# A four-layer hybrid decoder: norm in halves on one table set, recurrence blocks written directly, filler products

## What was changed

- Norm: ScalarE's tables are chosen by hand, with a set that holds both Ln and Exp loaded ahead; the refinement of the root takes three steps for four; the affine store is made in two halves of 512 columns, each announced by itself, and TensorE transposes half by half.
- Recurrence: the products of the levels 64, 32 and 16 are written as small blocks straight into the place of the level-8 product, so that five slices are masked and added for eight; the diagonal's products of both chunks go to a bank of their own.
- Fillers: products whose result nobody reads (ident times 512 columns of the constants) are put ahead of waits in TensorE's program: 13 in a layer, and 7 more behind the experts of the first three layers.

Counts of a semaphore that follow from the halves are left out of the diff below, which is cut to its core.

```diff
@@ -88,6 +88,9 @@
 LEVELS = [64, 32, 16, 8, 4, 2, 1]
 NL = len(LEVELS) + 1
+DIRECT = 3
+NM = NL - DIRECT
+
 def constants():
@@ -109,7 +112,7 @@
         masks.append((block_i == block_j) & (i < mid) & (j >= mid))
     parts["spans"] = np.concatenate(spans + [i > j], 1)
-    parts["masks"] = np.concatenate(masks, 1)
+    parts["masks"] = np.concatenate([sum(masks[:DIRECT + 1])] + masks[DIRECT + 1:], 1)
     parts["ident"] = np.eye(P)
     at, n = {}, 0
     for name, a in parts.items():
@@ -204,8 +207,8 @@
                 if 1 <= h <= HH:
                     f.add(("X", l, h - 1), rot(8), "A")
                     for c in range(TC):
-                        for b in range(2):
-                            f.add(("sc", l, h - 1, c, b), rot(8), "V")
+                        f.add(("sc", l, h - 1, c), rot(8), "V")
+                    f.add(("dg", l, h - 1), rot(8), "V")
                 if h >= 2:
                     f.add(("pv", l, h - 2), rot(8), "V")
         else:
@@ -574,6 +577,11 @@
                 for b in before if isinstance(before, list) else [before] if before else []:
                     pe.wait_ge(*drained(b))
+            def keep_busy(n, bank_no):
+
+                for _ in range(n):
+                    nc.tensor.matmul(psum[:, bank_no, :], ident, const[:, 0:HB], start=True, stop=True)
+
             def transposes(key, parts):
                 free(key)
@@ -587,10 +595,10 @@
                         if c == 0:
                             pe.wait_ge(x_in, 16)
-                    else:
-
-                        pe.wait_ge(x_ready, TC * j + c + 1)
                     for half in range(2):
+                        if j >= 0:
+
+                            pe.wait_ge(x_ready, 2 * (TC * j + c) + half + 1)
                         transposes(("xT", j, c, half), [x[:, c, (4 * half + i) * P:(4 * half + i + 1) * P] for i in range(4)])
             def wait_xT(j, c=TC - 1):
@@ -768,16 +776,25 @@
                         nc.tensor.matmul(bank(key, P), qk[:, g % 2, 0, NL - 1, :], qk[:, g % 2, 1, NL - 1, :],
                                          start=True, stop=True).then_inc(bank_filled, 1)
                         for c in range(TC):
-                            for b in range(2):
-                                key = ("sc", l, g, c, b)
-                                free(key)
-                                for i in range(4):
-                                    if 4 * b + i < NL - 1:
-                                        kk = qq = qk[:, g % 2, c, 4 * b + i, :]
-                                    else:
-                                        kk, qq = kT[:, g, c * P:(c + 1) * P], qT[:, g, c * P:(c + 1) * P]
-                                    last = nc.tensor.matmul(bank(key, P, i * P), kk, qq, start=True, stop=True)
-                                last.then_inc(bank_filled, 1)
+                            key = ("sc", l, g, c)
+                            free(key)
+                            for i in range(DIRECT, NL - 1):
+                                kk = qk[:, g % 2, c, i, :]
+                                nc.tensor.matmul(bank(key, P, (i - DIRECT) * P), kk, kk, start=True, stop=True)
+                            for i, m in enumerate(LEVELS[:DIRECT]):
+                                for b in range(P // (2 * m)):
+                                    at = 2 * m * b
+                                    last = nc.tensor.matmul(psum[at:at + m, FILLS.bank[key], at + m:at + 2 * m],
+                                                            qk[:, g % 2, c, i, at:at + m],
+                                                            qk[:, g % 2, c, i, at + m:at + 2 * m],
+                                                            start=True, stop=True, skip_group_check=True)
+                            last.then_inc(bank_filled, 1)
+                        key = ("dg", l, g)
+                        free(key)
+                        for c in range(TC):
+                            last = nc.tensor.matmul(bank(key, P, c * P), kT[:, g, c * P:(c + 1) * P],
+                                                    qT[:, g, c * P:(c + 1) * P], start=True, stop=True)
+                        last.then_inc(bank_filled, 1)
                     if h >= 2:
                         g = h - 2
                         key = ("pv", l, g)
@@ -826,6 +843,10 @@
                 pe.wait_ge(sems["h_ready"], n + FREE)
                 for u in range(GU):
+                    if u and last_quad and sems is first:
+
+                        pe.wait_ge(sems["xw_ready"], n * 2 + (2 + FREE))
+                        keep_busy(2, 1)
                     if u % (GU // 2) == 0:
                         pe.wait_ge(sems["xw_ready"], n * 2 + (u // (GU // 2) + 1 + FREE))
@@ -904,6 +925,8 @@
                     convolution(l)
                 pe.wait_ge(w_r_in, 32 * (l + 1))
+                free(("xT", 2 * l, 0, 0))
+                keep_busy(3, FILLS.bank["xT", 2 * l, 0, 0])
                 for c in range(TC):
                     x_transposes(2 * l, [c])
                     wait_xT(2 * l, c)
@@ -918,17 +941,24 @@
                 key = ("rank", l)
                 free(key)
+                keep_busy(2, FILLS.bank[key])
                 pe.wait_ge(picked_ready, l + 1)
                 nc.tensor.matmul(bank(key, NE), strict, picked[:, 0, :], start=True, stop=True)
                 nc.tensor.matmul(bank(key, NE, NE), ones, picked[:, 0, :], start=True, stop=False)
                 nc.tensor.matmul(bank(key, NE, NE), strict, picked[:, 1, :], start=False, stop=True)
                 nc.tensor.matmul(bank(key, NE, 2 * NE), ones, picked[:, 0, :], start=True, stop=False)
                 nc.tensor.matmul(bank(key, NE, 2 * NE), ones, picked[:, 1, :], start=False, stop=True).then_inc(bank_filled, 1)
+                keep_busy(2, FILLS.bank["logits", l])
                 free(("moe banks", l))
                 experts(l)
                 runs = more_path(pe, l, runs, experts_more)
                 if l < DEPTH - 1:
-                    x_transposes(2 * l + 1)
+                    free(("xT", 2 * l + 1, 0, 0))
+                    keep_busy(4, FILLS.bank["xT", 2 * l + 1, 0, 0])
+                    x_transposes(2 * l + 1, [0])
+                    free(("xT", 2 * l + 1, 1, 0))
+                    keep_busy(3, FILLS.bank["xT", 2 * l + 1, 1, 0])
+                    x_transposes(2 * l + 1, [1])
         @block.scalar
@@ -973,7 +1003,9 @@
                 act.wait_ge(lfz_ready, j + 1)
                 step(nc.scalar.activation(lf_t, lf_z, ACT.Abs))
                 step(nc.scalar.activation(lf_t, lf_t, ACT.Exp, scale=-1.0))
+                nc.scalar.preload_act_table_set("natural_log")
                 nc.scalar.activation(lf_t, lf_t, ACT.Ln, bias=1.0).then_inc(lfe_ready, 1)
+                nc.scalar.preload_act_table_set("natural_log_exp_and_others")
                 for m in range(4):
                     key = ("q", l, m)
                     act.wait_ge(*filled(key))
@@ -1170,9 +1206,14 @@
                     step(ins)
                     dve.wait_ge(seed_ready, TC * j + c + 1)
-                    refine(rstd[:, c:c + 1], ve[:, c:c + 1], nt[:, c:c + 1])
-                    v.scalar_tensor_tensor(out=x[:, c, :], in0=x[:, c, :], scalar=rstd[:, c:c + 1], in1=affine[:, 1, :],
-                                           op0=ALU.mult, op1=ALU.add).then_inc(x_ready, 1)
+                    y, val, tmp = rstd[:, c:c + 1], ve[:, c:c + 1], nt[:, c:c + 1]
+                    step(v.tensor_scalar(tmp, y, y, val, ALU.mult, ALU.mult))
+                    step(v.tensor_scalar(tmp, tmp, -0.5, 1.5, ALU.mult, ALU.add))
+                    step(v.tensor_tensor(y, y, tmp, ALU.mult))
+                    for h in range(NH):
+                        xh = x[:, c, h * HB:(h + 1) * HB]
+                        v.scalar_tensor_tensor(out=xh, in0=xh, scalar=rstd[:, c:c + 1], in1=affine[:, 1, h * HB:(h + 1) * HB],
+                                               op0=ALU.mult, op1=ALU.add).then_inc(x_ready, 1)
             def attention(l, j):
@@ -1272,13 +1313,19 @@
                         for c in range(TC):
                             dve.wait_ge(sc_ready, TC * g + c)
-                            for b in range(2):
-                                key = ("sc", l, g, c, b)
-                                dve.wait_ge(*filled(key))
-                                v.tensor_tensor(masked[:, 4 * b:4 * b + 4, :], bank(key).rearrange("p (i t) -> p i t", i=4),
-                                                masks.rearrange("p (i t) -> p i t", i=NL)[:, 4 * b:4 * b + 4, :],
-                                                ALU.mult).then_inc(drained_by["V"], 1)
-                            dve.wait_ge(*drained(key))
+                            key = ("sc", l, g, c)
+                            dve.wait_ge(*filled(key))
+                            v.tensor_tensor(masked[:, 0:NM - 1, :], bank(key).rearrange("p (i t) -> p i t", i=NM - 1),
```

(16 more changed lines are left out.)

## What the kernel has to compute

```python
for layer in range(DEPTH):
    kind = layer % N_MIXERS
    ...
    x = layer_norm(DEEPNORM_ALPHA * x + mixed, ln_mix_g[layer], ln_mix_b[layer])
    ffn = hierarchical_moe(x, ...)
    x = layer_norm(DEEPNORM_ALPHA * x + ffn, ln_ffn_g[layer], ln_ffn_b[layer])

# inside hgrn2, per chunk and head
b = jnp.cumsum(gb, axis=-2)
diff = b[:, :, :, None, :] - b[:, :, None, :, :]
decay = jnp.exp(jnp.where(causal[:, :, None], diff, -jnp.inf))
scores = jnp.einsum('bhtk,bhsk,bhtsk->bhts', qb, kb, decay)
```

## Baseline

| what | before |
|---|---|
| median of three runs (lowest to highest) | 1679.04 us (1663.44 to 1679.24) |
| the profiled execution's own time | 1668.56 us |
| its span in the profile | 1666.7 us |
| TensorE matmul busy | 1383.7 us (83%) |
| VectorE busy | 372.7 us (22%) |
| ScalarE busy | 270.5 us (16%) |
| mean granted TensorE clock | 0.927 |
| HBM read | 485.83 MB, 292 GB/s over the span |
| chain that ended last | PE 58%, DMA 27%, DVE 9%, ACT 4%, issue 2% |

### Its profile

How to read it: one execution, slowest core, us unless ns; L and a number is a source line. 1 busy time by engine, 2 the same in 40 slices (tenths; PEclk the granted TensorE clock), 3 DMA queues, 4 the chain that set the end, 5 groups by cost and what they waited for, 6 DMA issues and landing times.

```text
span 1666.7 us, 17463 instructions
## 1 busy us (share of the span) xinstructions
PE 1383.7 (83%) x7400; PEld 768.9 (46%) x7400; DVE 372.7 (22%) x888; ACT 270.5 (16%) x550; POOL 69.9 (4%) x112
## 2 busy tenths in 40 slices
PE   7999797875999969797767998887677999798784
PEld 6765432321564754432324874433226865433231
DVE  0243310003101982210102033111012233311012
ACT  0233111002122331111002001111001133211011
POOL 3100000000001410000000000000001100000000
PEclk9999899897999979899996999998988999899898
DMA  9733399999444007499999643799998443399995
GB/s 330 272 152 151 152 429 427 428 426 426 186 151 152 1 2 276 187 427 428 427 428 401 281 174 128 300 427 427 427 428 340 150 154 152 110 429 427 427 427 249
DMA packets 36579, 488.15 MB, mean 293 GB/s; under 512 B 4369, under 2 KB 4689, under 8 KB 7441
## 3 DMA queue, kind: packets, MB, share of 16 engines
q1 hardware_dynamic: 33248, 476.13, 69.2%
q0 software_dynamic: 3104, 9.36, 1.9%
q10 hardware_dynamic: 144, 1.46, 0.2%
HBM read 485.83 MB, written 1.05 MB: 292 GB/s over the span
## 4 chain that ended last, share of the span: by engine, by line
PE 58%; DMA 27%; DVE 9%; ACT 4%; issue 2%; SPq 0%; DVEq 0%; ACTq 0%
DMA ring<-in_units 15%; PE psum L611 14%; DMA work<-in_units 12%; PE psum L623 8%; PE psum L839 7%; PE psum L641 7%; PE psum L819 6%; PE psum L865 5%; PE psum L871 4%; PE psum L631 1%; PE psum L913 1%; PE psum L581 1%; ACT L965 1%; DVE work L1267 1%; DVE work L1282 1%
## 5 line engine op out<-in xcount | busy, mean ns | idle before, releaser
L839 PE MATMUL psum<-ring,work 128*32 128x512 f32 x1424 | 188.2, 665 | 79.1 <-DMA ring<-in_units 79.1
L611 PE MATMUL psum<-xT,ring 128*128 128x256 f32 x1024 | 229.0, 387 | 4.8 <-DMA ring<-in_units 3.1
L611 PEld LDWEIGHTS psum<-xT,ring 128*128 128x128 f32 x1024 | 198.8, 195 | 34.5 <-issue 6.4
L871 PE MATMUL psum<-work 128*128 128x512 f32 x256 | 128.8, 626 | 49.0 <-DVE work L1410 26.0
L819 PE MATMUL psum<-work,x 128*128 128x128 f32 x1024 | 142.5, 297 | 22.8 <-ACT work L1059 12.7
L819 PEld LDWEIGHTS psum<-work,x 128*128 128x128 f32 x1024 | 130.9, 207 | 59.4 <-issue 59.4
L1405 DVE TENSOR_TENSOR work<-work,psum 128x256 f32<-128x256 f32 x32 | 13.5, 421 | 571.2 <-ACT work L1065 571.2
L839 PEld LDWEIGHTS psum<-ring,work 128*32 128x32 f32 x1424 | 43.8, 116 | 210.6 <-issue 138.8
L623 PE MATMUL psum<-ring,xT 128*128 128x512 f32 x320 | 138.2, 593 | 0.0
L871 PEld LDWEIGHTS psum<-work 128*128 128x128 f32 x256 | 43.8, 191 | 140.7 <-DVE work L1410 57.5
L946 ACT ACTIVATE work<-psum 128x512 f32<-128x512 f32 (+2 forms) x112 | 59.4, 539 | 242.2 <-PE psum L623 136.5
(11 more groups left out here) (187 smaller groups left out, 1171.3 us busy)
## 6 DMA issues: line engine op xcount, KB each, us to landing
ring<-in_units SPq DMA_DIRECT2D x163, 2048.0 KB, 28.9
work<-in_units SPq DMA_DIRECT2D x63, 2048.0 KB, 32.1
affine<-in_ln_mix_g POOLq DMA_DIRECT2D x4, 512.0 KB, 11.2
affine<-in_ln_mix_b POOLq DMA_DIRECT2D x4, 512.0 KB, 16.2
affine<-in_ln_ffn_g POOLq DMA_DIRECT2D x4, 512.0 KB, 4.2
affine<-in_ln_ffn_b POOLq DMA_DIRECT2D x4, 512.0 KB, 5.1
const<-in_const ACTq DMA_DIRECT2D x1, 1428.0 KB, 18.1
x<-in_x SPq DMA_DIRECT2D x1, 1024.0 KB, 5.0
```

The lines of the kernel that those rows point to most:

```text
L611: last = nc.tensor.matmul(bank(key, T, s * T), w[:, k, at:at + P], xT[:, k, :], start=(k == 0), stop=(k == KD - 1))
L839: last = nc.tensor.matmul(psum[rows, 0, :].rearrange("p (t f) -> p t f", t=2), xw[:, par, k, rows], w[:, e, kk], start=(k == 0), stop=(k = ...
L871: last = nc.tensor.matmul(psum[:, 4 + NH * c + h, :], hT[:, FC + c, :], y_sb[:, h * HB:(h + 1) * HB], start=False, stop=last_quad, skip_gr ...
```

## Measured

New time over old: 0.9733, so faster.

The changed kernel takes 1631.69 us (median of four runs, 1626.66 to 1632.65) against 1679.14 us before (1663.44 to 1683.58). The ratio is 0.9733, with a 95% interval of 0.9704 to 0.9762: 2.7% faster. The profiled execution took 1632.65 us with a span of 1630.9 us, at a mean granted clock of 0.962 (0.927 before). TensorE is busy longer than before, 1416.1 us (87%).

A forecast was written before the change was run, and what follows sets the result against it. One chain through VectorE, ScalarE and TensorE was taken to set the pace where the change acts, not transfers; norm 15, recurrence 14 and fillers 20 sum to 49 us off 1679, so 1630 us, between 1606 and 1654.

The forecast's parts named there:

- the norm: Norm before mixers and experts: removed table load, one step fewer and half stores take 15 us off the kernel.
- the fillers: Filler products on TensorE: three clock losses recovered per layer, 5 us, 20 us in all.
- a clock that fillers keep up: Between mixer and experts the granted clock is 0.81; fillers recover the time that products lose there.
- the residual: Between mixer and experts: four products with 512 columns took 3.55 us there, 1.96 us later; the fillers' pricing example.
- the last quad and the norm behind the experts: Places said to hold part of the fillers' 20 us, besides the stage between mixer and experts.
- the ring of weights is full there: Between mixer and experts: the full ring stands still until the experts start, so time saved there moves all that follows.
- 2 us for each of eight norms, 16 us; I count 15: Norm: 1.5 us from two chunks plus TensorE starting about 0.6 us earlier, for each of eight norms.
- a wait of 0.54 us, a step of 0.19 us and half a store: Norm, per chunk: VectorE's wait and one dependent step go, 1.5 us for two; half the 1.28 us store starts TensorE earlier.
- The recurrence, forecast at 14 us: Recurrence, VectorE busy 67.41 of 72 us: 18 us saved over 16 chunks, counted as 14 for TensorE's extra products and handoff.
- the smaller reduction: Recurrence, each of 16 chunks: 1024 elements (1.925 us) shrink to 640, about 1.2 us.
- The masks: Recurrence, each chunk: two masks of 0.682 us become one and a quarter.
- The way to a slower kernel: Waits not holding the fillers: 73 products at 0.89 us, 65 us on TensorE, against 29 us gained; 1715 us, chance 0.03.

## Review

### Why the prediction was right in the sum, and wrong in two of its terms

1630 us were forecast and 1631.69 us measured. That the sum came so close is luck: one term, the norm (counted at 15 us, measured at 0.3 to 3 us), was too large, and another, the fillers (counted at 20 us, measured at 27 to 29 us), was too small.

**Main cause: the fillers, and of them the few in the router's wait.** Fillers are products whose result nobody reads, put ahead of waits in TensorE's program. Without the 73 fillers the changed kernel took 1658.78 us; that is 29 us of the gain by the ratios (0.9907 and 0.9733), 27 us by the times. Left with only the 16 that stand ahead of the rank and the gather products, it took 1633.62 us. In the wait for the router on VectorE, TensorE had stood still in layer 1 of the kernel before for 2.63 us ahead of the rank products (which give each token its place at its expert) and 2.51 us ahead of the gather (which brings the tokens there), and the gathers then ran at about half speed. Without any filler all eight gathers of the four layers took 3.70 to 3.76 us, behind the 16 fillers 2.02 us each. From the start of the second output projection to the first expert product the mean granted clock lay between 0.80 and 0.88 without fillers, and between 0.94 and 0.97 with the 16. The Trainium skill, on the page "TensorE: Matmul & The Clock Gate" in the section "What's actually happening", says that the array runs at 1.2 GHz or at 2.4 GHz; the trace agrees, 3.75 us against 2.02 us for the same products.

The mechanism of the forecast, a clock that fillers keep up, was right; the products that gain by it are others than those it was priced on. It took the residual (x times a constant, 3.55 us in place of 1.96 us) as its example. The residual products of all four layers took 21.1 us in the trace of the kernel before and 24.1 us in that of the changed kernel: that loss was not recovered. The places that the forecast named besides, the last quad and the norm behind the experts, gave nothing that can be measured: with only the 28 fillers between mixer and experts the kernel took 1628.7 us.

A saving ahead of the experts reaches the end of that layer undiminished, because the ring of weights is full there: without fillers SyncE waited 29.8 us for the first slot that the experts of layer 1 free. The first freed slot lets the loads run on: without fillers the first load of layer 1's experts after the stage was issued at 674.55 us, and the last unit that the chain shows landed at 859.97 us; with seven fillers a layer these were 663.43 us and 848.61 us. Both are 185 us apart. The views are SyncE's timeline and the chain that ended last, without fillers and then with seven a layer:

```profile
674.55 0.33 SPq L439 DMA_DIRECT2D ring<-in_units  x1
...
820.76 39.21 DMA ring<-in_units
```

```profile
663.43 5.48 SPq L439 DMA_DIRECT2D ring<-in_units  x4
...
807.75 40.86 DMA ring<-in_units
```

Between mixer and experts the 16 fillers save 17 us, 14 of them in the gathers. The rest of their 24 us lies in the experts and the norm behind them, where the forecast counted on nothing but the fillers put there: from the first expert product to the next mixer, or to TensorE's last product, the traces have 864.1 us in sum without fillers and 850.7 us with the 16, and the mixers take back 4 us of it. In layer 1 this shows behind the last landing: with the 16 fillers the last quad has products of 3.26, 1.92 and 1.98 us where it had 3.62, 2.82 and 3.78 us without any, although neither kernel has a filler there. Why fewer products there run at the low clock is open.

**The step that failed: "2 us for each of eight norms, 16 us; I count 15".** With the old norm put back and all else kept, the kernel took 1631.99 us against 1631.69 us. The forecast read a wait of 0.54 us, a step of 0.19 us and half a store rightly on VectorE and took them for waits of TensorE, but VectorE isn't what TensorE waits for ahead of the experts. There TensorE has its own row of work (fillers, transposes, router, residual) between x of chunk 0 and x of chunk 1. The stage has the same length with either norm in layers 0, 2 and 3: in layer 0 the start of the second output projection to the first expert product is 194.13 - 141.91 = 52.2 us with the new and 192.77 - 140.55 = 52.2 us with the old one. In layer 1 it is 54.1 us with the new norm and 52.2 us with the old, with the residual at the low clock. So beside the fillers four of eight norms gave nothing.

Without the fillers the table load did stand on TensorE's path there, by a way that the forecast doesn't have: ScalarE drains the transposes that the router products wait for, and it came to that drain only behind the load. That wait is 3.12 us in the kernel before and, with no filler, 3.12 us with the old norm and 1.84 us with the new, in all four layers (here layer 1, old and new, from two kernels that both have the new recurrence):

```profile
649.85 3.60 PE L936 MATMUL psum<-w_router,xT 128*128 128x36 f32 x16 [3.12 <-ACT xT L976]
```

```profile
647.12 2.29 PE L936 MATMUL psum<-w_router,xT 128*128 128x36 f32 x16 [1.84 <-ACT xT L976]
```

The difference is the load, 1.28 us; four times that is 5 us, beside 1663.9 us measured with the old norm and 1658.78 us with the new one (the intervals of their ratios overlap). With the fillers ahead of the transposes the wait is 0.78 us with either norm: fillers and new norm cover the same wait.

The norms behind the experts do lie on the path: from the first expert product to the next mixer, or to the end, the change is 2.4, 1.3 and 1.0 us shorter than the kernel with the old norm in layers 0, 1 and 3. In the profiled executions this was lost again elsewhere. The first 384 input products of layer 2 took 84.82 us in the change's trace and 83.13 us with the old norm, one more stretch at the low clock. And in layer 2 TensorE issued nothing for some 5 us behind the experts, with nothing in the trace that it waits for, and then still had four fillers to run at the low clock. The timeline of the changed kernel there:

```profile
1225.31 5.79 PE L583 MATMUL psum<-const 128*128 128x512 f32 x8 [5.17 <-issue]
...
1230.94 1.04 PE L589 MATMUL psum<-const,x 128*128 128x128 f32 x8
```

VectorE had the first half of x written at about 1223.2 us (a store of two halves, 1.41 us, from 1222.50 us on), so the transposes came 7.7 us late. From the first expert product to the next mixer, layer 2 took 219.0 us in the changed kernel and 217.3 us with the old norm. The Trainium skill's page "ScalarE: Activation LUTs" says in "Table sets: the hidden batching unit" that one set holds exp and ln. The trace agrees: the load of 1.28 us between Ln and Exp is gone.

**The recurrence, forecast at 14 us**, is worth 12 us by the times and 14 us by the ratios (with the old one put back the kernel took 1643.62 us, ratio 0.9816). VectorE set the pace, 67.41 of 72 us busy, and the smaller reduction was priced rightly: 1265 ns measured, 1.2 us forecast. The masks cost a little more, 685 and 278 ns for one and a quarter of 682 ns. The forecast's own figures make 1.2 us a chunk and 20 us in all, not the 1.1 us and 18 us that it states; measured were 15.6 us. A part that the forecast didn't have: the unchanged multiplications by q rose from 423 to 527 ns, 5.8 us of busy time (25.8 us against 20.0 us), which took back over a third of what reduction and masks saved (30.8 + 20.5 - 20.2 - 11.0 - 4.5 = 15.6 us).

**The way to a slower kernel**, fillers that the waits do not hold, did not come about, and its price was wrong. Four records with 512 columns are two products, not four: the trace has 146 records for 73 fillers, 72.5 us busy. At 0.89 us a record a filler is 1.78 us on a low clock, so the 65 us that the forecast put on them should have been 130 us. The fillers ahead of the rank and the gather products fell into waits; the 2.58 us ahead of the router's transposes in each layer did not, yet without these twelve the kernel took 1628.98 us, the same within the noise.

By ratios the parts add up: 0.0174 for the fillers, 0.0083 for the recurrence and 0.0016 for the norm are 0.0273, and the change measured 0.0267.

### What to carry to other kernels

Where TensorE waits two or three microseconds for another engine and then works on the path, look at the length of the products behind the wait and compare it with the same products elsewhere in the trace. If they take twice as long, a filler or two inside that wait can pay more than a shorter wait; four a layer brought 24 us here, and all 73 brought 29 us. Before counting a faster step on one engine, follow the next product on TensorE back: if it comes behind TensorE's own work, the step is worth nothing. Look for other ways to that product too: here the table load held TensorE not by the norm's result but by the drain that stood behind the load on ScalarE.

### What the hardware showed that was not expected

- VectorE's multiplications by q (two SBUF tensors, 128x128) take nearly twice as long while GpSimd multiplies too. Sorted by whether over half of its time lies inside GpSimd multiplications, 32 of the 56 did before the change, with a mean of 530 ns, and 24 did not, with 281 ns. After the change all 56 did, with 527 ns: 24 times 246 ns is 5.9 us, the whole growth of that group. With the old recurrence put back and all else kept, the mean is 423 ns again, as before the change. With the shorter work of VectorE in each head the two engines multiply at the same time. The Trainium skill ("GPSIMD Engine Reference", "Specifications") says that GpSimd shares its SBUF interfaces with VectorE and contends with its instructions that have two SBUF inputs; the trace agrees with that.
- The time of the kernels without fillers varies, and their mean granted clock with it. Ten runs of the kernel with the new recurrence alone went from 1653.6 us at 0.931 to 1673.16 us at 0.920; the change went from 1626.66 to 1632.65 us. The profiled execution of before (1668.56 us) is one of the short ones, so the two traces differ by 36 us in span where the medians differ by 47 us.
- The gap of some 5 us on TensorE behind the experts of layer 2 stands in several kernels, with and without fillers; in the kernel without the twelve fillers ahead of the router's transposes it stands behind those of layer 1 (5.14 us). Without fillers it hides in the wait for x: VectorE had the first half of x written at about 1246.5 us, 1.7 us ahead of the row below, so a faster norm could not have shortened all of it. This is the row without fillers; its cause was not tried and stays open.

```profile
1248.21 1.94 PE L589 MATMUL psum<-const,x 128*128 128x128 f32 x8 [4.80 <-issue]
```
